# Set-up of the S5 tables reordered between the engines, and a token norm that goes row by row, in an eight-core two-layer decoder step

**Profile.** How to read it: one execution, slowest core, us unless ns; L and a number is a source line. 1 busy time by engine, 2 the same in 40 slices (tenths; PEclk the granted TensorE clock), 3 DMA queues, 4 the chain that set the end, 5 groups by cost and what they waited for, 6 DMA issues and landing times.

```text
span 3163.1 us, 48676 instructions; the slowest of 8 cores (3135.8 to 3163.1 us)
## 1 busy us (share of the span) xinstructions
PE 2815.1 (89%) x16771; PEld 1416.3 (45%) x16771; DVE 1225.9 (39%) x2184; ACT 1099.8 (35%) x2041; POOL 1006.1 (32%) x1144
## 2 busy tenths in 40 slices
PE   2576599779999889999989899999999999987999
PEld 2464245334444445444434344444444444433453
DVE  4686146424343343410125444444444444432301
ACT  3433332332313332312144462626252535333120
POOL 2343363625525262614140120304040404024040
PEclk9787799989999999999999999999999999998999
DMA  9999487769768797755453434545453545353344
GB/s 142 161 141 177 134 240 222 197 191 244 201 186 226 215 242 201 226 160 199 167 185 142 160 132 150 181 136 196 143 196 137 193 140 187 129 169 94 100 134 137
DMA packets 170603, 546.68 MB, mean 173 GB/s; under 512 B 25244, under 2 KB 93116, under 8 KB 127804
## 3 DMA queue, kind: packets, MB, share of 16 engines
q1 hardware_dynamic: 114476, 498.21, 49.7%
q0 software_dynamic: 51152, 45.09, 11.7%
q10 hardware_dynamic: 4736, 0.26, 0.2%
HBM read 539.26 MB, written 96.14 MB: 201 GB/s over the span
## 4 chain that ended last, share of the span: by engine, by line
PE 76%; DMA 10%; DVE 4%; issue 3%; ACT 3%; POOL 2%; SPq 2%; DVEq 0%; ACTq 0%; POOLq 0%
PE bank L1322 26%; PE bank L1312 24%; PE bank L1332 6%; PE bank L1343 5%; PE bank L1353 4%; DMA W<-wup 3%; DMA xst<-xp 3%; PE bank L1381 1%; PE bank L1303 1%; DMA trb<-sTr 1%; PE bank L2247 1%; PE bank L1393 1%; PE bank L1251 1%; ACT HN L1479 1%; PE bank L1213 1%
## 5 line engine op out<-in xcount | busy, mean ns | idle before, releaser
L1312 PE MATMUL bank<-XT,W 128*128 128x512 bf16 x4096 | 957.4, 387 | 72.4 <-DMA W<-wup 25.7
L1322 PE MATMUL bank<-W,Hh 128*128 128x512 bf16 x4096 | 942.1, 383 | 3.6 <-DVE Otok L1821 3.3
L1935 POOL TENSOR_TENSOR Hh<-Hh 128x512 bf16<-128x512 bf16 x512 | 551.2, 1080 | 762.9 <-ACT Hh L1550 760.3
L1312 PEld LDWEIGHTS bank<-XT,W 128*128 128x128 bf16 x4096 | 390.8, 99 | 530.8 <-issue 127.3
L1322 PEld LDWEIGHTS bank<-W,Hh 128*128 128x128 bf16 x4096 | 388.9, 98 | 451.6 <-issue 35.5
L1550 ACT ACTIVATE Hh<-bank 128x512 bf16<-128x512 f32 x512 | 306.2, 598 | 701.6 <-PE bank L1312 699.9
L1805 DVE TENSOR_TENSOR scf<-bank,bias 128x512 f32<-128x512 f32 x248 | 160.3, 685 | 302.4 <-PE bank L1381 297.0
L1332 PE MATMUL bank<-W,XTg 128*128 128x512 bf16 x1024 | 231.5, 388 | 22.2 <-DVE HNt L1750 19.3
L1609 ACT ACTIVATE exb<-scf 128x512 bf16<-128x512 f32 x248 | 152.1, 628 | 242.4 <-DVE scf L1805 174.1
L1852 POOL TENSOR_SCALAR rstd<-ssq 128x4 f32<-128x4 f32 x24 | 5.5, 228 | 602.1 <-ACT HNt L1535 601.3
L1332 PEld LDWEIGHTS bank<-W,XTg 128*128 128x128 bf16 x1024 | 101.3, 100 | 149.6 <-issue 35.9
(11 more groups left out here) (366 smaller groups left out, 3023.3 us busy)
## 6 DMA issues: line engine op xcount, KB each, us to landing
W<-wup SPq DMA_DIRECT2D x128, 1024.0 KB, 6.7
W<-wdn SPq DMA_DIRECT2D x128, 1024.0 KB, 5.5
W<-wglu SPq DMA_DIRECT2D x32, 1024.0 KB, 7.3
W<-wkvq SPq DMA_DIRECT2D x27, 1024.0 KB, 5.0
wyb<-sWy SPq DMA_DIRECT2D x48, 384.0 KB, 9.0
wup<-w_up POOLq DMA_DIRECT2D x16, 1024.0 KB, 23.8
wdn<-w_down POOLq DMA_DIRECT2D x16, 1024.0 KB, 27.2
R<-xp SPq DMA_DIRECT2D x8, 2048.0 KB, 18.8
```

What stands on the lines that cost most here:

```text
L1312: ins = e.matmul(m.banks[b][:, 0:512], lhsT=W[:, kt, (ft % 4) * 128:(ft % 4 + 1) * 128], rhs=m.XT[:, kt, :], start=(kt == 0), stop=(kt == 7))
L1322: ins = e.matmul(m.banks[b][:, 0:512], lhsT=m.Hh[:, ft, r * 128:(r + 1) * 128], rhs=W[:, f, :], start=(ft == 0), stop=(ft == 31))
L1935: e.tensor_tensor(out=m.Hh[:, ft, :], in0=m.Hh[:, ft, :], in1=m.Hh[:, ft, :], op=ALU.mult).then_inc(*S["squared"].up((l, u, ft)))
```

**Timings so far.**

| what | value |
|---|---|
| median time | 3171.67 us |
| the profiled execution | 3164.73 us, span of the slowest core 3163.1 us |
| spans of the eight cores | 3135.8 to 3163.1 us |
| granted TensorE clock, mean of each core | 0.955 to 0.960 of full speed |
| busy: TensorE | 2815.1 us (89%) |
| busy: VectorE, ScalarE, GpSimd | 39%, 35%, 32% |
| chain that ended last | TensorE 76%, DMA 10%, VectorE 4%, issue 3%, ScalarE 3%, GpSimd 2%, SyncE's queue 2% |

**Task.**

```python
# layer 0: S5 state-space mixer (64 groups x 16 channels, 64 complex states each), GLU, squared-ReLU MLP
hn = rmsnorm(x, norm_mix[0])
ab, bb = s5_discretize(a_re, a_im, log_dt, b_re, b_im)      # exp, cos, sin per state
xr, xi = associative_scan(ab, bb @ hn)                       # over the tokens
y = xr @ c_re - xi @ c_im + d_skip * hn
z = gelu(y) @ w_glu;  x = x + z[:, :1024] * sigmoid(z[:, 1024:])
x = x + square(relu(rmsnorm(x, norm_ffn[0]) @ w_up[0])) @ w_down[0]
# one shared K|V of layer 0's output, K with a norm per head
kv = rmsnorm(x, kv_norm) @ w_kv
# layer 1: query projection, norm per head, attention over a window of 128 with sinks, w_o, then the MLP again
x = x + attention(rmsnorm(q), k, v) @ w_o
x = x + square(relu(rmsnorm(x, norm_ffn[1]) @ w_up[1])) @ w_down[1]
```

**Modification.** C is loaded as whole rows (`rawC`) and put in its place by three copies on VectorE and ScalarE. The first four weight casts leave the set-up and stand later in the list, two at a time; the roots of the first eight rows are taken four at a time, and GpSimd takes them after the first table products. GpSimd does the sum of the two table products in place of VectorE (`r0_summed`), and ScalarE copies the last state of a scan in place of GpSimd; in the first chunk GpSimd no longer writes the first column of each scan. The stores of the samples' states get a step of their own behind the first GLU products, the row loads stand two rows ahead of their use, and the wait for all table stores moves from the first GLU product to the first up product. The token norm takes each row's root by itself, and the first rows stand between the last products before it. The diff is cut to its core.

```diff
+        for k, src in enumerate((m.c_re, m.c_im)):
+            e.dma_start(out=m.rawC[:, k, :], in_=src[0].rearrange("g c n -> g (c n)")).then_inc(*S["c_loaded"].dma("all"))
         e.dma_start(out=m.gB[:], in_=m.norm_mix[0].partition_broadcast(128)).then_inc(*S["gain_loaded"].dma())
...
-        for k, src in enumerate((m.c_re, m.c_im, m.c_re)):
-            e.dma_start(out=m.natC[:, :, k * 64:(k + 1) * 64], in_=src[0]).then_inc(*S["c_loaded"].dma("all"))
...
-        for i in range(4):
-            w.wait_ge(*S["x0_loaded%d" % i].at(i))
-        for n in range(4):
-            self.pool_cast(e, w)
...
+    def pool_xr0(self, e, w, k):
+        m, S = self.m, self.S
+        r = slice(4 * k, 4 * k + 4)
+        w.wait_ge(*S["x_squared"].at(4 * k + 3))
+        e.tensor_scalar(out=m.rstdc[:, r], in0=m.ssqc[:, r], scalar1=EPS, scalar2=None, op0=ALU.add).then_inc(*S["x_rstd"].up())
+        w.wait_ge(*S["x_rstd"].last())
+        sig = S["x_rstd"].up(4 * k + 3)
...
+        e.copy(out=m.natC[:, :, 64:128], in_=m.rawC[:, 1, :].rearrange("g (c n) -> g c n", c=16)).then_inc(*S["act_setup"].up("c_placed"))
...
+        w.wait_ge(*S["c_loaded"].at("all"))
+        for k in range(2):
+            e.tensor_copy(out=m.natC[:, :, k * 128:k * 128 + 64], in_=m.rawC[:, 0, :].rearrange("g (c n) -> g c n", c=16)).then_inc(*S["dve_setup"].up("c_placed"))
...
-        norm = lambda tag, u: ([("ss", tag, u, r) for r in range(4)] + [("rs", tag, u)] + [("hn", tag, u, r) for r in range(4)]
-                               + [("tx", tag, u, i) for i in range(4)])
+        chain = lambda tag, u: [(k, tag, u, r) for k, r in (("ss", 0), ("rs", 0), ("ss", 1), ("hn", 0), ("rs", 1), ("ss", 2), ("hn", 1), ("rs", 2), ("ss", 3), ("hn", 2), ("rs", 3), ("hn", 3))]
+        turns = lambda tag, u: [("tx", tag, u, i) for i in range(4)]
+        norm = lambda tag, u: chain(tag, u) + turns(tag, u)
+
+        def closing(heavy, tag, u):
+
+            c, n = chain(tag, u), len(heavy)
+            return heavy[:n - 2] + c[:1] + heavy[n - 2:n - 1] + c[1:3] + heavy[n - 1:] + c[3:6], c[6:] + turns(tag, u)
         kvq = lambda u: [s for i in range(13) for s in ([("kvq", u, i)] if i < 12 else []) + ([("kvn", u, i - 1)] if i else [])]
         glu = lambda u: [("glu", u, i) for i in range(16)]
 
...
-        P.append(("xr", 0))
-        sample = [("sho", 0), ("sho", 1), ("sge",), ("sgt",)]
-        P.extend(sample)
+        P.extend([("xld", 1, 0), ("xld", 1, 1), ("sho", 0), ("sho", 1)])
         for j in range(4):
-            spread(glu(0)[4 * j:4 * j + 4], self.s5_norm(1)[j * 3:(j + 1) * 3])
-            P.append(("sgl", j))
-        P.extend(norm(0, 0))
+            heavy = glu(0)[4 * j:4 * j + 4]
+            if j == 3:
+                heavy, rest = closing(heavy, 0, 0)
+            spread(heavy, self.s5_norm(1)[max(j - 1, 0) * 4:j * 4])
+            P.extend(([("sge",), ("sgt",), ("shs",)] if j == 0 else [("gains",)] if j == 1 else []) + [("sgl", j)])
+        P.extend(rest)
         blocks = {0: (range(8, 10), range(10, 13)), 1: (range(13, 16), range(16, 18)), 2: (range(18, 20), range(20, 22)),
...
-                spread(glu(u + 1), between)
-                second = self.merge(norm(0, u + 1), second[:16]) + second[16:]
+                spread(glu(u + 1)[:12], between)
+                heavy, rest = closing(glu(u + 1)[12:], 0, u + 1)
+                P.extend(heavy)
+                second = self.merge(rest, second[:16]) + second[16:]
...
-        for r in range(9):
-            S += ([("xld", c, r), ("xq", c, r)] if r < 8 else []) + ([("xn", c, r - 1)] if r else [])
+        S = [("xld", c, 0), ("xld", c, 1)] if c > 1 else []
+        for r in range(8):
+            S += [("xq", c, r), ("xn", c, r)] + ([("xld", c, r + 2)] if r < 6 else [("",)])
...
-            w.wait_ge(*S["r0_made"].last())
...
-        e.tensor_tensor(out=m.R02[:], in0=ins_b(m.BC[3][:, gs, :], 2, 8), in1=ins_b(m.c2R[:, gs, :], 3, 16), op=ALU.mult).then_inc(*S["r0_made"].up())
-        w.wait_ge(*S["r0_made"].last())
-        e.tensor_tensor(out=R0[:], in0=R0[:], in1=m.R02[:], op=ALU.add).then_inc(*S["r0_made"].up((g, h)))
+        e.tensor_tensor(out=m.R02[:], in0=ins_b(m.BC[3][:, gs, :], 2, 8), in1=ins_b(m.c2R[:, gs, :], 3, 16), op=ALU.mult).then_inc(*S["r0_made"].up((g, h)))
...
-    def pool_rs(self, e, w, tag, u):
-        m, S = self.m, self.S
-        w.wait_ge(*S["ssq"].at((tag, u, 3)))
-        e.tensor_scalar(out=m.rstd[:, 0:4], in0=m.ssq[:, 0:4], scalar1=EPS, scalar2=None, op0=ALU.add).then_inc(*S["norm_root"].up())
+    def pool_rs(self, e, w, tag, u, r):
+        m, S = self.m, self.S
+        rs = m.rstd[:, r:r + 1]
+        w.wait_ge(*S["ssq"].at((tag, u, r)))
+        e.tensor_scalar(out=rs, in0=m.ssq[:, r:r + 1], scalar1=EPS, scalar2=None, op0=ALU.add).then_inc(*S["norm_root"].up())
...
+        w.wait_ge(*S["r0_made"].at((g, h)))
+        e.tensor_tensor(out=m.R0[h][:], in0=m.R0[h][:], in1=m.R02[:], op=ALU.add).then_inc(*S["r0_summed"].up((g, h)))
...
+        if g < 8:
+            return
         w.wait_ge(*S["x_weighed"].at((g, h, 0)))
...
+    def act_m(self, e, w, g, h):
+
+        m, S = self.m, self.S
+        gi = (g % 8) * 8 + 4 * h
+        w.wait_ge(*S["scanned"].at((g, h)))
+        if g % 8 == 0 and g:
+            w.wait_ge(*S["carried"].at((g // 8 - 1,)))
+        e.copy(out=m.Gend[:, :, gi:gi + 4].rearrange("p s g -> p g s"), in_=m.Gs[h][:, :, :, 65]).then_inc(*S["g_end"].up((g, h)))
...
-    def sp_sho(self, e, w, k, b, before):
-        m, S = self.m, self.S
-        if k == 0:
-            return
+    def sp_shs(self, e, w):
```

More of the change, by code:

```diff
@@ L450, in sp_setup @@
                 e.dma_start(out=m.x0[r][s * 64:(s + 1) * 64], in_=self.x_rows(0, s, r)).then_inc(*S["x0_loaded%d" % (r // 2)].dma(r // 2))
+        e.dma_start(out=m.Dv[:], in_=m.ssm_d[0].partition_broadcast(128)).then_inc(*S["skip_loaded"].dma("all"))
+        for dst, src in ((m.Dg, m.ssm_d[0]), (m.Dgain, m.norm_mix[0])):
+            e.dma_start(out=dst[:], in_=ins_b(src.rearrange("(b f) -> b f", f=128), 1, 16)).then_inc(*S["sd_loaded"].dma("all"))
         for k, src in enumerate((m.st_re, m.st_im)):
@@ L499, in pool_setup, with pool_sns @@
         e.memset(m.H0[:], 0.0).then_inc(*S["pool_set"].up("zero"))
+        for h in range(2):
+            e.memset(m.tA[h][:, :, :, 0:2], 0.0).then_inc(*S["pool_set"].up())
+    def pool_sns(self, e, w):
+        m, S = self.m, self.S
         w.wait_ge(*S["sn_done"].at("sq"))
@@ L503, in pool_setup @@
         e.tensor_tensor(out=m.ssqs[:], in0=m.ssqs[:], in1=m.srstd[:], op=ALU.pow).then_inc(*S["sn_root"].up("all"))
-        for i in range(4):
-            w.wait_ge(*S["x0_loaded%d" % i].at(i))
-        for n in range(4):
-            self.pool_cast(e, w)
+    def pool_xr0(self, e, w, k):
[5 more added lines that the diff above has]
+        sig = S["x_rstd"].up(4 * k + 3)
+        e.tensor_tensor(out=m.rstdc[:, r], in0=m.rstdc[:, r], in1=m.mhalf[:, 0:4], op=ALU.pow).then_inc(*sig)
+        for i in range(3):
+            S["x_rstd"].table[4 * k + i] = S["x_rstd"].count[0]
     def pe_setup(self, e, w):
@@ L564, in act_setup, with act_sns, act_snu @@
             e.copy(out=m.BC[k // 2][:, :, c0:c0 + 8].rearrange("p g c -> p c g"), in_=m.banks[(2 + k) % 8][:].rearrange("p (c g) -> p c g", c=8)).then_inc(*S["c_out"].up(k))
+    def act_sns(self, e, w):
+        m, S = self.m, self.S
+        w.wait_ge(*S["sx_loaded"].at("all"))
+        e.activation(out=m.sHN[:], in_=m.sRt[:], func=AF.Square, scale=SCALE_D, accum_out=m.ssqs[:]).then_inc(*S["sn_done"].up("sq"))
+    def act_snu(self, e, w):
+        m, S = self.m, self.S
+        w.wait_ge(*S["sn_root"].at("all"))
+        e.activation(out=m.sHN[:], in_=m.sRt[:], func=AF.Copy, scale=m.ssqs[:]).then_inc(*S["sn_done"].up("hn"))
+        w.wait_ge(*S["sn_done"].at("hn"))
+        for t in range(4):
+            e.dma_start(out=m.sU[:, t].rearrange("(b s) f -> s b f", s=16), in_=m.sHN[t * 16:(t + 1) * 16].rearrange("s (b f) -> s b f", b=8)).then_inc(*S["su_stored"].dma("all"))
     def dve_setup(self, e, w):
@@ L600, in dve_setup @@
         one(e.scalar_tensor_tensor(out=m.Ht1[:], in0=m.Ht1[:], scalar=SHIFT, in1=m.Ht2[:], op0=ALU.subtract, op1=ALU.subtract), "r64")
+        t0, t1, t2, fr, fi = m.t0[:], m.t1[:], m.t2[:], m.fr[:], m.fi[:]
+        tt(t1, m.AR[:], m.AR[:], ALU.mult)
+        tt(t2, m.AI[:], m.AI[:], ALU.mult)
+        tt(t1, t1, t2, ALU.add)
+        one(e.reciprocal(out=t1, in_=t1))
+        w.wait_ge(*S["c_loaded"].at("all"))
+        for k in range(2):
+            e.tensor_copy(out=m.natC[:, :, k * 128:k * 128 + 64], in_=m.rawC[:, 0, :].rearrange("g (c n) -> g c n", c=16)).then_inc(*S["dve_setup"].up("c_placed"))
         w.wait_ge(*S["gain_loaded"].at("all"))
@@ L646, in dve_setup, with dve_dv @@
             ts(tb[:], m.P8i[:, :, i], -1.0)
-        tt(m.Dv[:], m.Dv[:], m.gB[:], ALU.mult)
+    def dve_dv(self, e, w):
+        m, S = self.m, self.S
+        w.wait_ge(*S["skip_loaded"].at("all"))
```

(48 more changed lines are left out.)

84 lines of the change are left out of this document (35 added, 49 removed).

**Forecast.** The prediction took TensorE's products to set the pace over most of the span, with gains where it idles: 24 + 18 + 12 + 6 + 8 + 14 = 82 us, less 4 us for DMA, giving 3094 us, range 3060 to 3128 us.

**Outcome.** Change in run time: -1.7%.

The changed kernel takes 3116.4 us, the median of 4 runs (3115.25 to 3118.23); the kernel before takes 3171.67 us. The ratio is 0.9831, with a 95% interval of 0.9809 to 0.9853: 1.7% faster, about 54 us (the two medians differ by 55.3 us). The profiled execution took 3115.25 us; its slowest core (core 4) has a span of 3113.7 us, where the slowest of the kernel before (core 1) had 3163.1 us, and the median core went from 3144.7 to 3103.9 us. The experiments ran on chips on which the cores of one die had a lower clock than the others, in the kernel before too (cores 4 to 7 in the first four, cores 0 to 3 in the last three), so their ends and starts are read from the four cores of the other die, and the last three have no time ratio.

What follows compares the result with a forecast made beforehand.

Steps and rivals of the forecast that it cites:

- 78: Whole kernel: the forecast gain in us, from terms summing to 82 us less 4 us for DMA.
- 6 us at the first norm: Norm at 349 to 363 us: shrinks by 6 of 14 us.
- the 14 us after it: Later norms, which cost 22 us of TensorE's 31.8 us norm wait, with row loads of later chunks: 14 us saved.
- The tables start about 24 us earlier: Set-up: without GpSimd's wait for rows of x and casts, and with C in whole rows, 24 us saved.
- The table stage shrinks by 18 us: 120 to 292 us: GpSimd leaves scan steps, VectorE loses some 11 us; 18 us saved after moved casts and ScalarE's waits.
- 4 us for them: DMA, fully loaded until 325 us: denser work may wait for it, so 4 us come off the gain.
- its rival of 3185 us: First 325 us bound by DMA queues, saved time returns as waits, GpSimd norm steps delay: 3185 us; slower had chance 0.04.
- 12 us from the later state stores: 292 to 325 us: TensorE is busy 19.3 of 33 us behind state stores; with these later about 12 us go.
- 8 us where rows are loaded in the first up products: Stretch to 404 us, rows loaded one by one: 12.5 us of idle time, of which 8 us are saved.
- layer 1 no change: Most of the span, where TensorE's products set the pace: nothing there changes.

Runs made afterwards that it cites:

- the first four: Changed kernel with, in turn: late GpSimd start (ratio 0.9933), sum back on VectorE (0.9866), one root for four rows (0.9814), later chunks' row loads as before (0.9936).
- the last three: Changed kernel with, in turn: GpSimd's wait and four casts behind the samples' root (3119.2 us, comparable cores), twelve cast semaphores (3095.9 us), no sum (3100.5 us).

**Why the kernel got 54 us faster, and why not 78.**

The outcome has two main causes of about the same size. The first is that rows of later chunks are loaded two ahead of their use, and the first two before the stores of the samples' states. With these loads and the order of their steps put back the kernel is only 0.6% faster than before (ratio 0.9936, 0.9902 to 0.9971, against 0.9831 for the whole change). On the four cores whose clock is comparable with that of the changed kernel's trace it ends 18 us later than the changed kernel, in one trace each and in the median of all runs. The second is the earlier start of the tables, with GpSimd free of the rows of x and of four casts. With that wait and those casts put back, behind the root of the samples' norm, the first table product comes 13 us later and the end of the four comparable cores 19 us later (18 us over all runs). The other 14 us by which the tables start earlier come from the rest of the rebuilt set-up, C in whole rows and the later roots among it, which was not tried alone. Giving the sum of two table products to GpSimd was worth 5 to 7 us.

The row-by-row norm, which was to bring 6 us at the first norm and part of the 14 us after it, costs time. With one root for four rows put back, the four comparable cores end 11 us earlier in the traces (3078.0 to 3090.8 us in three runs, against 3101.5 to 3103.9 us in four runs of the changed kernel). The kernel's own time does not resolve this (ratio 0.9814, 0.9746 to 0.9883).

The forecast was 3094 us with a range of 3060 to 3128 us; the time is 3116.4 us, in the range and 22 us above its middle. The steps were further off than that. Read off the starts of the stages on the median core, they add up to 40.8 us and not to 78. In the two traces the slowest core, which is the metric, gained 49.4 us (3163.1 to 3113.7 us), because it lay 18.4 us behind the median core before and 9.8 us after. Nobody forecast that part and no run explains it: that the time lies in the range is in part luck. Step by step:

- *The tables start about 24 us earlier.* Right: 27.8 us, of which 13 us go with GpSimd's wait for rows of x and the four casts. GpSimd stood behind work that the first table product did not need.
- *The table stage shrinks by 18 us, because GpSimd leaves the scan steps and VectorE loses 11 us.* This step failed: the stage got 7.7 us longer. Two things were missing. VectorE did not get 11 us less busy in it (173.9 us on core 4, 169.8 us before), because GpSimd, no longer waiting, now runs beside VectorE's scans and products: 32 scans went from 809 to 1196 ns each, and 16 `Hm` products from 700 to 1528 ns. With the sum put back on VectorE the scans fell to 898 ns and the table products rose to 1416 to 1496 ns. And DMA is at the end of the stage: the first GLU weight tile takes 23.4 to 28.8 us to land on the eight cores, against 11.9 to 14.0 us before. On four of the eight cores the first GLU product starts within 1 us of its landing, where the tile landed 11 us or more ahead before. With twelve instead of eight casts in flight GpSimd's wait for a cast (up to 19.9 us) went and the last scan of core 4 came 15 us earlier, but then all eight cores started GLU within 1 us of the tile's landing, and the median of the comparable cores 4 us later than in the changed kernel. The forecast had named full DMA queues, but took 4 us for them and kept the rest as its rival of 3185 us; what happened is neither of the two, but a part of that rival, in this stage and the next.
- *12 us from the later state stores, 6 us from the first norm.* Failed: from the first GLU to the first up product the stretch is 5.4 us longer. TensorE's wait in the middle of the GLU products (11.9 us on core 4) is gone, but waits for weight tiles took its place (4.3 to 9.0 us on seven of the eight cores): the fourth tile takes 17.7 to 23.6 us to land, against 8.7 to 11.5 us before. The DMA share is 1.03 there (0.81 before, on core 4), and casts take up to 123.8 us to land. With four of the casts put back ahead of the tables the fourth tile took 5.7 to 13.6 us, no core waited for it, and the stretch took 57.9 to 59.9 us, less than the 61.4 us before and the 69.8 us of the changed kernel (medians of the eight cores). So it is the crowded DMA that ate this gain; what the later stores bring alone was not tried. For the first norm TensorE still waits 10.3 us (9.4 us before, on core 4), and 11.3 us with one root for four rows.
- *8 us where rows are loaded in the first up products.* Too small: 11.1 us, with ScalarE's wait for rows falling from 14.6 to 2.8 us in that stretch of core 4.
- *14 us from later norms and row loads.* The size is close, 15.0 us from the GLU of unit 1 to the end, but not by the mechanism. 9.4 and 7.7 us come in two stretches behind GLU products alone, and they remain with the old norm and with the old loads. The likeliest of what these kernels share is the row steps' place among the first twelve of sixteen GLU products; that was not tried alone. And the forecast gave layer 1 no change, where the changed kernel loses 9.7 us: about 1.1 us from the up to the K, V and Q products of most units and 0.8 us to the next up products. With one root for four rows this loss is gone on the comparable cores, and TensorE waits 13.8 instead of 21.9 us for the norm over the span.

What stays open: why the early casts cost the table stage more than their own time (first GLU product 29 us later for a start 13 us later), and how much of that is the samples' path. The clock has a small part in the outcome: the median core ran 246 us of its span at the lower of its two levels (1.2 instead of 2.4 GHz), against 276 us before. From these numbers I estimate its share at no more than 15 us, what it would be if TensorE had been busy in all of the 30 us; it is a consequence of less idle time as much as a cause, and was not tried apart.

**What to carry to other kernels.**

When a waiting engine is set free, ask what its instructions will now run beside, and which transfers will now fall together: here both ate into the gain of a stage whose start had moved 28 us. Loads into a ring of two buffers, issued two rows ahead and ahead of stores on the same queue, were worth 18 us for an edit of a few lines. Splitting a small step into rows did not shorten TensorE's longest wait for it (10.3 us, and 11.3 us unsplit) and cost about 1 us a time where TensorE is full: try such a split by itself before it goes in with other changes.

**What the runs showed of the hardware.**

A VectorE product with two operands in SBUF takes 0.69 us alone and 2.38 or 3.08 us beside GpSimd products, and a scan 750 ns alone in every trace. Taking one of GpSimd's instructions away moved the collisions to others instead of ending them (scans 1258 ns without the sum, 1196 ns with it). Products whose input comes from a bank were not stretched: `tA<-bank` took 0.68 us throughout. A 1 MB weight tile issued while casts filled the queues took 23.4 to 28.8 us to land on the eight cores, and the same tile 11.9 to 14.0 us in the kernel before; over the whole span of the changed kernel such GLU tiles took 7.6 us in the median.
